# A gated-linear-attention layer: reading out the states with one product for each head on half of the array's rows

### What does this kernel compute?

```python
    state, states = scan over chunks of 64 tokens:  state = g[..., None] * state + ds     # (64, 128) for each head
    o = jnp.einsum('bnchk,bnhkv->bnchv', qc, states)     # every token of chunk n reads the state at its end
    o_gla = _rmsnorm(o_gla, gla_norm_w[i]).reshape(b, s, GLA_WIDTH)
    y_gla = o_gla * jax.nn.silu(g_gla)
```

### What does the change do?

The queries are stored densely (`q_rows`, 128 rows for the two heads of a pair, 512 tokens). For each pair and chunk, `pair_out` does two fp32 products, one for each head, on rows 0 to 63 and 64 to 127 of the array, with 64 columns each, into a bank for each head. The two halves of a pair's read-out now stand together: pair 0 wholly ahead of the first value tile, pair 1 wholly after slice 5 of the second. The read-out and the means of the last block take other places among the first convolution tiles. ScalarE waits for both halves of a pair ahead of a head's square, copies the queries in one instruction instead of two, and GpSimd no longer clears the two `q_diag` tiles at the start. Scaling, gate and store of a head work on one head of 512 tokens.

```diff
@@ -193,9 +193,8 @@
         R = over("R", [P, TB], r_at)
         R_lo = over("R_lo", [P, TB], r_at, F32R)
         qd_at = r_at + ROW
-        q_diag0 = over("q_diag0", [P, NCH, 2, CHUNK], qd_at)
         hist = over("hist", [P, NCH, 2, DV], qd_at + 2 * ROW)
-        q_diag = [q_diag0, over("q_diag1", [P, NCH, 2, CHUNK], qd_at + 6 * ROW)]
+        q_rows = [over("q_rows0", [P, TB], qd_at), over("q_rows1", [P, TB], qd_at + 6 * ROW)]
         sg_at = qd_at + 8 * ROW
         sg = over("sg", [P, HEADS, TB], sg_at)
         hsq = over("hsq", [P, TB], sg_at + 4 * ROW)
@@ -501,9 +500,7 @@
             def store_heads(b):
                 for h in range(HEADS):
                     sp.wait_ge(head_step, 2 * (4 * b + h) + H_DONE)
-                    tokens = slice(h % 2 * TB // 2, (h % 2 + 1) * TB // 2)
-                    sp.dma_start(y_scratch[b, :, h // 2 * 2:h // 2 * 2 + 2, tokens],
-                                 y_sb[:, h % 2].rearrange("p (h t) -> p h t", h=2)).then_inc(y_stored[h % 2], 16)
+                    sp.dma_start(y_scratch[b, :, h], y_sb[:, h % 2]).then_inc(y_stored[h % 2], 16)
 
             def gla(b):
 
@@ -709,7 +706,7 @@
             sp.dma_start(mask[:], masks[:, 0:P + 2]).then_inc(consts_loaded, 16)
             sp.dma_start(ident[:], masks[:, P + 2:]).then_inc(consts_loaded, 16)
             sp.dma_start(bias[:], b_alpha).then_inc(consts_loaded, 16)
-            sp.wait_ge(memsets, 6)
+            sp.wait_ge(memsets, 4)
             for i in range(3):
                 sp.dma_start(wup_raw[32 * i:32 * i + RANK], w_up).then_inc(up_loaded, 16)
             for i in range(4):
@@ -744,8 +741,6 @@
             pool.memset(ones[:].bitcast(F32), 1.0).then_inc(memsets, 1)
             pool.memset(eps[:], EPS).then_inc(memsets, 1)
             pool.memset(hist[:, NCH - 1], 0.0).then_inc(memsets, 1)
-            for pair in range(2):
-                pool.memset(q_diag[pair][:], 0.0).then_inc(memsets, 1)
             pool.memset(wup_raw[:], 0.0).then_inc(memsets, 1)
             pool.memset(member_of[:].bitcast(F32), 0.0).then_inc(memsets, 1)
 
@@ -1222,17 +1217,15 @@
 
             def pair_out(b, pair, c):
 
-                half = c // (NCH // 2)
                 if c == 0 and pair == 0:
-
-
                     pe.wait_ge(s_updated, 2 * NCH * (b + 1))
-                elif pair == 1 and c % (NCH // 2) == 0:
-
-                    pe.wait_ge(head_step, 2 * (4 * b + half) + H_SCALED)
-                bank = ps[O_BANK[half]][:].rearrange("p (h c t) -> p h c t", h=2, c=NCH // 2)
-                mm = nc.tensor.matmul(bank[:, :, c % (NCH // 2)], hist[:, c, pair], q_diag[pair][:, c],
-                                      start=True, stop=True)
+                elif c == 0:
+                    pe.wait_ge(head_step, 2 * (4 * b + 1) + H_SCALED)
+                for odd in range(2):
+                    rows = slice(DK * odd, DK * odd + DK)
+                    tokens = slice(CHUNK * c, CHUNK * c + CHUNK)
+                    mm = nc.tensor.matmul(ps[O_BANK[odd]][:, tokens], hist[rows, c, pair], q_rows[pair][rows, tokens],
+                                          start=True, stop=True)
                 if c % (NCH // 2) == NCH // 2 - 1:
                     mm.then_inc(o_done, 1)
 
@@ -1343,7 +1336,8 @@
 
                 if tail:
                     pair_half(b - 1, 0, 0)
-                    v_tile(b, 0, lambda k: pair_half(b - 1, 0, 1) if k == 2 else None)
+                    pair_half(b - 1, 0, 1)
+                    v_tile(b, 0, lambda k: None)
                     head_stat(b - 1, 0)
                     ka_tile(b, 0)
                     head_stat(b - 1, 1)
@@ -1351,8 +1345,9 @@
                         ka_tile(b, t)
 
                     def turn_and_out(k):
-                        if k % 4 == 1:
-                            pair_half(b - 1, 1, k // 4)
+                        if k == 5:
+                            pair_half(b - 1, 1, 0)
+                            pair_half(b - 1, 1, 1)
                         if k == 3:
                             turn_a(b)
 
@@ -1497,17 +1492,15 @@
                 last = NB - 1
                 if k < 8:
                     pair_out(last, 0, k)
-                if k == 9:
+                if k == 12:
                     head_stat(last, 0)
-                elif k == 14:
+                elif k == 16:
                     head_stat(last, 1)
-                elif 20 <= k < 24:
-                    pair_out(last, 1, k - 20)
-                elif 26 <= k < 30:
-                    pair_out(last, 1, k - 22)
-                elif k == 31:
+                elif 24 <= k < 32:
+                    pair_out(last, 1, k - 24)
+                elif k == 39:
                     head_stat(last, 2)
-                elif k == 37:
+                elif k == 44:
                     head_stat(last, 3)
 
             def ple_tile(t, m, acc_ap, tokens):
@@ -1596,7 +1589,7 @@
 
             pe.wait_ge(memsets, 1)
             turn_over(AHEAD_OF_MEAN)
-            pe.wait_ge(memsets, 5)
+            pe.wait_ge(memsets, 3)
             pe.wait_ge(first_sum, 7)
             first_mean_of(HALF_A).then_inc(first_mean, 1)
             turn_over(AHEAD_OF_KEYS)
@@ -1678,12 +1671,8 @@
                 if not is_first(b):
                     act.wait_ge(o_done, HEADS * b)
                 wait_tile(act, GLA, b, 8 + t)
-                for odd in range(2):
-                    rows = slice(DK * odd, DK * odd + DK)
-                    mm = nc.scalar.activation(
-                        q_diag[t][rows, :, odd], ps[MAIN[(8 + t) % 3]][rows, :].rearrange("p (c t) -> p c t", c=NCH),
-                        ACT.Copy, scale=DK ** -0.5)
-                mm.then_inc(evacuated, 1)
+                nc.scalar.activation(q_rows[t][:], ps[MAIN[(8 + t) % 3]][:], ACT.Copy, scale=DK ** -0.5).then_inc(
+                    evacuated, 1)
 
             def g_out(b, h):
                 if not is_first(b):
@@ -1691,7 +1680,7 @@
                 evacuate(b, 10 + h, sg[:, h], ps[MAIN[(10 + h) % 3]][:], ACT.Silu)
 
             def head_squares(b, h):
-                act.wait_ge(o_done, 4 * b + h + 1)
+                act.wait_ge(o_done, 4 * b + h // 2 * 2 + 2)
                 if h > 0:
                     act.wait_ge(head_mean, 4 * b + h)
                 nc.scalar.activation(hsq[:], ps[O_BANK[h % 2]][:], ACT.Square)
@@ -2039,7 +2028,7 @@
                     nc.scalar.activation(VH[:, i], early_v[i].rearrange("p (k c) -> p k c", k=KT), ACT.Copy).then_inc(
                         v_hi, 1)
 
-            act.wait_ge(memsets, 5)
+            act.wait_ge(memsets, 2)
             nc.scalar.preload_act_table_set(LOG_EXP)
             first_square(HALF_A, first_loaded, range(KT), first_sq)
             key_hi(0)
@@ -2061,7 +2050,7 @@
                     value_hi((2 + k // 5,))
             act.wait_ge(consts_loaded, 48)
             nc.scalar.activation(suffix[:], mask[:, 0:P], ACT.Copy).then_inc(suffix_ready, 1)
-            act.wait_ge(memsets, 7)
+            act.wait_ge(memsets, 5)
             nc.scalar.activation(member_of[:, NCH - 2:NCH], member, ACT.Copy).then_inc(suffix_ready, 1)
             act.wait_ge(up_loaded, 48)
             nc.scalar.activation(wup[:], wup_raw[:], ACT.Copy).then_inc(up_hi, 1)
@@ -2110,9 +2099,7 @@
             def head(b, h):
 
                 n = 4 * b + h
-                pair, half = h // 2, h % 2
-                tokens = slice(half * TB // 2, (half + 1) * TB // 2)
-                flat = y_sb[:, h % 2].rearrange("p (h t) -> p h t", h=2)
+                flat = y_sb[:, h % 2]
                 dve.wait_ge(head_rstd, n + 1)
                 if not (is_first(b) and h < 2):
                     dve.wait_ge(y_stored[h % 2], 16 * (2 * b + h // 2))
@@ -2120,8 +2107,8 @@
                                                scalar=vec[:, V_GLA:V_GLA + 1], in1=rt[:],
                                                op0=ALU.mult, op1=ALU.mult).then_inc(head_step, 1)
                 dve.wait_ge(head_step, 2 * n + H_SCALED)
-                dve.wait_ge(evacuated, 14 * b + 12 + 2 * pair)
-                nc.vector.tensor_tensor(flat, flat, sg[:, 2 * pair:2 * pair + 2, tokens], ALU.mult).then_inc(
+                dve.wait_ge(evacuated, 14 * b + 12 + h // 2 * 2)
+                nc.vector.tensor_tensor(flat, flat, sg[:, h], ALU.mult).then_inc(
                     head_step, 1)
 
             def a_low(b):
@@ -2582,7 +2569,7 @@
                 nc.vector.tensor_tensor(XL[:, k, half], raw[:, k, half], XH[:, k, half].bitcast(F32),
                                         ALU.subtract).then_inc(done, 1)
 
-            dve.wait_ge(memsets, 5)
+            dve.wait_ge(memsets, 3)
             for k in range(1, KT):
                 first_sums(HALF_A, k, first_sq, first_sum)
             dve.wait_ge(w_hi, 1)
```

### What did one profiled run look like?

One profiled execution on the slowest core, in us unless ns is written; L12 is line 12 of the kernel. 1 busy time (PEld: TensorE's weight loads), 2 busy tenths in 40 slices (PEclk: granted clock), 3 DMA queues, 4 the chain that ended last, 5 costly groups with the idle time before them and its releaser, 6 DMA issues.

```text
span 1972.8 us, 25514 instructions
## 1 busy us (share of the span) xinstructions
PE 1956.1 (99%) x9529; PEld 1627.4 (82%) x9529; DVE 1315.4 (67%) x1506; ACT 769.1 (39%) x1165; POOL 787.4 (40%) x857
## 2 busy tenths in 40 slices
PE   8999999999999999999999999999999999999997
PEld 7888888888888888888888888888888888888886
DVE  7766666767653685675685775784674657676766
ACT  5444354444433532323233323323222245454544
POOL 4766666766661133332432232165551113131311
PEclk9999999999999999999999999999999999999999
DMA  6345444354447423137432136765766975959572
GB/s 244 133 166 208 164 166 193 132 197 162 168 160 309 159 93 109 69 110 295 166 122 95 62 114 244 247 238 185 270 217 223 341 286 194 382 192 384 192 298 85
DMA packets 89588, 383.45 MB, mean 194 GB/s; under 512 B 12000, under 2 KB 22672, under 8 KB 69904
## 3 DMA queue, kind: packets, MB, share of 16 engines
q1 hardware_dynamic: 54032, 229.50, 30.9%
q0 software_dynamic: 35456, 152.63, 21.4%
HBM read 254.15 MB, written 127.93 MB: 194 GB/s over the span
## 4 chain that ended last, share of the span: by engine, by line
PE 96%; DVE 2%; ACT 1%; issue 0%; DMA 0%; POOL 0%; DVEq 0%; ACTq 0%; POOLq 0%
PE bank L1427 21%; PE bank L1421 21%; PE bank L1423 21%; PE bank L1106 8%; PE bank L1107 8%; PE bank L1110 8%; PE bank L1516 1%; PE bank L1518 1%; PE bank L1517 1%; PE bank L1234 1%; PE bank L1303 1%; DVE XL L2080 1%; PE bank L1133 1%; PE bank L1134 1%; PE bank L1101 0%; PE bank L1286 0%
## 5 line engine op out<-in xcount | busy, mean ns | idle before, releaser
L1421 PE MATMUL bank<-XH,WC 128*128 128x512 f32 x1792 | 698.6, 390 | 0.1
L1427 PE MATMUL bank<-XL,WC 128*128 128x512 f32 x1792 | 697.2, 389 | 0.0
L1423 PE MATMUL bank<-XH,WC 128*128 128x512 f32 x1792 | 697.1, 389 | 0.0
L2246 DVE TENSOR_TENSOR XL<-RQ,XH 128x1024 fp32r<-128x1024 f32 x224 | 287.1, 1316 | 250.2 <-ACT XH L1819 248.9
L1427 PEld LDWEIGHTS bank<-XL,WC 128*128 128x128 f32 x1792 | 336.4, 188 | 69.7
L1421 PEld LDWEIGHTS bank<-XH,WC 128*128 128x128 f32 x1792 | 336.5, 188 | 69.5 <-issue 0.5
L1423 PEld LDWEIGHTS bank<-XH,WC 128*128 128x128 f32 x1792 | 336.5, 188 | 69.3
L1819 ACT ACTIVATE XH<-RQ 128x1024 fp32r<-128x1024 f32 x224 | 227.3, 1053 | 207.1 <-PE bank L1427 189.6
L991 POOL TENSOR_TENSOR RQ<-RQ 128x1024 f32<-128x1024 f32 x50 | 121.6, 2453 | 202.7 <-DVE RQ L2265 188.3
L1106 PE MATMUL bank<-XH,QG 128*128 128x512 f32 x384 | 152.3, 397 | 0.0
L1047 POOL TENSOR_TENSOR acc<-acc,osq 128x512 f32<-128x512 f32 x52 | 73.1, 1405 | 192.5 <-ACT osq L1935 192.2
(11 more groups left out here) (224 smaller groups left out, 3125.5 us busy)
## 6 DMA issues: line engine op xcount, KB each, us to landing
WC<-w_scratch SPq DMA_DIRECT2D x49, 2048.0 KB, 9.4
RQ<-n_scratch POOLq DMA_DIRECT2D x32, 1024.0 KB, 5.4
w_scratch<-prep_hi POOLq DMA_DIRECT2D x84, 256.0 KB, 2.4
w_scratch<-PB POOLq DMA_DIRECT2D x84, 256.0 KB, 2.3
n_scratch<-raw SPq DMA_DIRECT2D x8, 2048.0 KB, 7.0
y_scratch<-y_sb SPq DMA_DIRECT2D x64, 256.0 KB, 2.9
RQ<-y_scratch POOLq DMA_DIRECT2D x16, 1024.0 KB, 6.3
xt<-xb_dram SPq DMA_DIRECT2D x64, 256.0 KB, 4.7
```

The source lines that it names most:

```text
L1421: nc.tensor.matmul(bank[:], WC[:, weights_of, q, 0, k], xh, start=(k == 0 and i in (P1, P2, P5)), stop=False, skip_group_check=True)
L1423: nc.tensor.matmul(bank[:], WC[:, weights_of, q, 1, k], xh, start=False, stop=False, skip_group_check=True)
L1427: mm = nc.tensor.matmul(bank[:], WC[:, weights_of, q, 0, k], xl, start=False, stop=(k == 3), skip_group_check=True)
L2246: nc.vector.tensor_tensor(XL[:, k], RQ[:, OPERAND[s % 7], 2 * h:2 * h + 2], XH[:, k].bitcast(F32), ALU.subtract).then_inc(sx_lo, 1)
```

### How long did it take before?

| | us |
|---|---|
| median of three runs | 1975.83 (1975.14 to 1976.48) |
| the profiled execution's own time | 1974.63 |
| its span | 1972.8 |
| TensorE (PE) busy | 1956.1 (99%) |
| VectorE (DVE) busy | 1315.4 (67%) |
| ScalarE (ACT) busy | 769.1 (39%) |
| GpSimd (POOL) busy | 787.4 (40%) |

### What did the forecast say?

TensorE was taken to bound the kernel. Gains of 3.5 us (pair 1), 0.8 us (pair 0) and 0 to 2 us (last block, start), less a little for new waits, made about 4.3 us: 1971.5 us, range 1967.5 to 1976.0.

### What happened to the run time?

The kernel now needs 0.62% more time.

The kernel became slower: 1989.03 us (1988.09 to 1989.58) beside 1975.89 us, a ratio of 1.0062 with an interval of 1.0050 to 1.0074, some 13 us. The profiled execution of the changed kernel has a span of 1987.4 us, 14.6 more than before; the granted clock is 0.998 in both. First the page's head, then the timeline of PE at the same read-out as in the earlier trace rows; pair 0 now stands in one piece.

What follows compares the result with a forecast made beforehand.

Steps and rivals of the forecast that it cites:

- TensorE's path bounds the kernel here: At the attention read-out: TensorE busy for 99% of the span, almost every wait in the attention blocks belonging to another engine.
- the price of a half-row product: Read-out groups: 0.08 us each, as for state increments; eight chunks 1.28 instead of 1.78 us, 0.50 us less.
- the halves don't overlap: Read-out: each half-row product costs 0.22 us like a whole one, adding some 28 us, about 2004 us; slower had chance 0.08.
- the milder form: Read-out: a mild form of halves not overlapping, with no gain on the products, ending near 1976 us.
- the last block's lone chunks: Last block's single chunks among convolution tiles: a gain of 0 to 1 us.
- The gain at the start: Kernel start: without clearing, which ScalarE awaited 3.0 us, weight loads go earlier into DMA queues shared with input; gain 0 to 1 us.

### Why was the prediction wrong?

The prediction gave 1971.5 us, 4.3 us less than before, from products on half of the rows that would be cheaper than whole-row products. The kernel took 1989.03 us beside 1975.89 us. The main cause is a price for each visit: every time TensorE goes from products on all 128 rows to products on halves of them and back, it loses 0.34 us. There are 30 such visits. Fourteen groups, the eight chunks of a pair of heads each, cost 2.13 us where they cost 1.78 us (4.9 us), and sixteen chunks alone among convolution products cost 0.56 us where they cost 0.23 us (5.4 us). Together that is 10.3 of the 13 us. Inside a visit nothing was gained to pay for it: a chunk's two half-row products take 0.22 us, as its one whole-row product did.

- **That TensorE's path bounds the kernel here was right.** It is busy for 99% of the span in both, and what the products lost is in the end.
- **The first step that failed is the price of a half-row product.** It was taken from the state increments, 0.08 us each, read as products that alternate between the two halves of the rows; that they load 64 columns and move 128, and the new ones the reverse, was taken to make no difference. Sixteen new ones cost 2.13 us instead of 1.28, 0.13 us each. The difference is in how many products run side by side. In every form that was measured, a record on its own part of the array follows the one before after some 0.11 us: 112 ns on all rows, 112 ns on one half, 109 ns on a quarter (64 rows, 64 columns). The increments take turns on four quarters, for they also write two halves of the output rows, so four records share a step; the read-outs load 128 columns and have only two halves. With the queries loaded and the states moved in 14 of the 16 products, which puts these on four quarters, the group fell from 2.13 to 1.63 us; with twice the columns moved it stayed at 2.18 us. The Trainium skill's page "TensorEngine Tiling (Array Packing)" (When to Use Tiling) advises this exchange of the loaded and the streamed operand, together with tiling of the columns, when the streamed one has 64 columns or fewer; the fall to 1.63 us agrees. The Trainium skill ("TensorE: Matmul & The Clock Gate", Step-by-step) says of a load that its time goes with the columns and that the number of rows doesn't matter. The load records agree, 190 ns with 128 columns on 128 rows, 187 on 64 rows, and 132 with 64 columns; but the step from one record to the next on the same part did not shorten with them.
- **What the change removed, the zeros, was free.** A whole-row record with 128 moved columns and a half-row record with 64 both follow the one before on their rows after 112 ns. Half the columns saved nothing, and the change made 512 records out of 256.
- **That the halves don't overlap, named as the way to the other side, did not happen.** With the two heads in turn, two loads start within 7 ns and the next two 112 ns later; with one head after the other, one starts every 112 ns, a group costs 3.51 us, and the kernel took 2007.72 us. The overlap is twofold, which is just what two products in place of one need to break even: the milder form that the prediction named, no gain on the products. The Trainium skill's page "TensorEngine Tiling (Array Packing)" (Key Properties) says that different tiles can run loads and products in parallel; the two loads within 7 ns agree.
- **The second step that failed is the price of a visit, which was left out.** The prediction gave the last block's lone chunks a gain of 0 to 1 us; they lost 5.4 us. Reading the same chunks together in two groups took 4.5 us off the span. The increments' group had shown the edge ahead of the prediction, a start 0.32 us after the last product where 0.23 is usual, and that was spread over 16 products instead of being counted for each visit. The trace shows the edge in the loads: that of the first whole-row read-out started 0.22 us ahead of its product (170.31 and 170.53 us), while at the start and at the end of a half-row group load and product start together (172.71 and 172.72 us, 174.65 and 174.65 us). The Trainium skill's page "TensorEngine Tiling (Array Packing)" (Key Properties) states that a change of the tiling drains TensorE; the 0.34 us, lost once a visit whether it holds one chunk or eight, agrees.
- **The gain at the start had the wrong sign.** Without the clearing GpSimd's first weight loads go out at 1.46 us instead of 3.25, and ScalarE's squares wait 3.5 us for the input, where they waited 0.3 us. The first mean moved from 8.9 to 12.2 us, the first logits by 1.5 us. With the clearing put back the first mean returned to 8.9 us; the kernel's 1987.71 us then lies too near to 1989.03 us to settle what this is worth in the end.
- **The places matter little.** The products of before in the new places took 1978.19 us, a ratio of 1.0008 with an interval of 0.9999 to 1.0018. They bring waits (VectorE's split ahead of the first value tile, 1.1 us at one convolution tile), about 2 us by the medians, not settled against zero.

### What carries over to other kernels?

Before splitting a product over the rows to drop zeros, ask what the zeros cost: here two half-row products side by side took as long as the one whole-row product with zeros. A price taken from another instruction holds only if that one fills the array in the same way; four quarters in turn were the price here, and the new products had two halves. And count the change of form for each visit: 0.34 us, which a group of 16 products bears more easily than two products standing alone.

### What did the runs show of the hardware that was not expected?

- A record of an fp32 product followed the one before it on the same part of the array after 109 to 112 ns, on all rows, on a half and on a quarter, with 128 or 64 columns loaded and 128 or 64 moved. Two halves in turn did two records in such a step, four quarters four.
- Going from whole-row to half-row products and back cost 0.34 us, in a group of 16 products as around two.
- Taking 1.8 us of clearing from GpSimd at the start delayed the first mean by 3.3 us; GpSimd's weight loads went out earlier, and the input that the mean needs landed later.
